# Moving the copy of the MLA keys and values from VectorE to ScalarE, with the rotary work put ahead of it

### Which function is being tuned?

```python
def mla_branch(c_q, c_kv, k_rope, q_norm_g, w_q_up, kv_norm_g, w_kv_up, cos, sin):
    B, S, _ = c_q.shape
    q = (rms_norm(c_q, q_norm_g) @ w_q_up).reshape(B, S, MLA_HEADS, MLA_NOPE_DIM + MLA_ROPE_DIM)
    kv = (rms_norm(c_kv, kv_norm_g) @ w_kv_up).reshape(B, S, MLA_HEADS, MLA_NOPE_DIM + MLA_V_DIM)
    q_nope, q_rot = q[..., :MLA_NOPE_DIM], q[..., MLA_NOPE_DIM:]
    k_nope, v = kv[..., :MLA_NOPE_DIM], kv[..., MLA_NOPE_DIM:]
    q_rot = apply_rotary(q_rot, cos[:, None, :], sin[:, None, :])
    k_rot = apply_rotary(k_rope, cos, sin)
    k_rot = jnp.broadcast_to(k_rot[:, :, None, :], (B, S, MLA_HEADS, MLA_ROPE_DIM))
    q_full = jnp.concatenate([q_nope, q_rot], axis=-1)[:, :, :, None, :]
    k_full = jnp.concatenate([k_nope, k_rot], axis=-1)
    o = blocked_attention(q_full, k_full, v, (MLA_NOPE_DIM + MLA_ROPE_DIM) ** -0.5)
```

### What was edited?

ScalarE takes the eight copies of keys and values, each scaled by the row's norm, after the unit split that precedes them in its order; they raise `s_acc_free` as before. VectorE, instead of waiting for the key and value product, first rotates queries and rotary key, with no unit split between them, then splits one unit, writes the first tile's rotary key beside the keys, waits for ScalarE's four releases, writes the second tile's and raises `rows_ready`. The splits that stood between the rotations now follow it. TensorE's program is unchanged.

```diff
@@ ScalarE @@
-                run(linear(1, 2, 4))
+                c.done += 1
+                advance(c.done + 4)
+                c.done += 1
+                act.wait_ge(s_used, c.done)
+                act.wait_ge(s_rstd, c.sums)
+                KF = ZU[:, :, 768:1536].rearrange("p t (h d) -> p t h d", d=QK_MLA)
+                VM = ZU[:, :, 1536:2048]
+                for n in range(4):
+                    t, hf = n // 2, n % 2
+                    kv = ps[:, acc_bank(c.acc), :].rearrange("p (h a d) -> p h a d", h=4, a=2)
+                    f = rstd[:, N_LAT + 2 + t:N_LAT + 3 + t]
+                    nc.scalar.activation(KF[:, t, 4 * hf:4 * hf + 4, 0:NOPE], kv[:, :, 0, :], ACT.Copy, scale=f)
+                    nc.scalar.activation(VM[:, t, 256 * hf:256 * hf + 256].rearrange("p (h d) -> p h d", h=4),
+                                         kv[:, :, 1, :], ACT.Copy, scale=f).then_inc(s_acc_free, 1)
+                    c.acc += 1
+                advance(c.done + 4)
@@ VectorE @@
-                VM = ZU[:, :, 1536:2048]
-                c.done += 2
-                dve.wait_ge(s_used, c.done)
-                for n in range(4):
-                    t, hf = n // 2, n % 2
-                    kv = ps[:, acc_bank(c.acc), :].rearrange("p (h a d) -> p h a d", h=4, a=2)
-                    f = rstd[:, N_LAT + 2 + t:N_LAT + 3 + t]
-                    V.tensor_scalar(KF[:, t, 4 * hf:4 * hf + 4, 0:NOPE], kv[:, :, 0, :], f, None, ALU.mult)
-                    V.tensor_scalar(VM[:, t, 256 * hf:256 * hf + 256].rearrange("p (h d) -> p h d", h=4),
-                                    kv[:, :, 1, :], f, None, ALU.mult).then_inc(s_acc_free, 1)
-                    c.acc += 1
-                advance(c.done + 4)
...
                     link(rotate(lambda t: Q[:, t, :, NOPE:].rearrange("p h (a d) -> p h a d", a=2),
                                 lambda t: (Q[:, t, :, NOPE:NOPE + 16], Q[:, t, :, NOPE + 16:]), RC_M, RS_M, MLA_H, 16,
                                 (t,)))
-                    c.done += 1
-                    advance(c.done + 4)
                 link(rotate(lambda t: KR[:, t, :].rearrange("p (h a d) -> p h a d", h=1, a=2),
                             lambda t: (KR[:, t, 0:16].unsqueeze(1), KR[:, t, 16:32].unsqueeze(1)), RC_M, RS_M, 1, 16))
+                c.done += 2
+                advance(c.done + 3)
                 for t in range(NT):
+                    if t == 1:
+                        dve.wait_ge(s_acc_free, c.acc + 4)
                     ins = V.tensor_copy(KF[:, t, :, NOPE:], KR[:, t, :].unsqueeze(1).broadcast_to([P, MLA_H, ROT]))
                 rows_done(ins)
-                if L == 1:
+                c.acc += 4
+                for _ in range(2 + L):
+                    advance(c.done + 4)
                     c.done += 1
                 staged((0, 6)[L])
                 advance(c.done + 4)
```

### Where does the old version spend its time?

The page is one execution under the profiler, slowest core; times in us unless marked ns, Lnnn a source line. Parts: engine busy times, 40 slices in busy tenths (PEclk is TensorE's granted clock), DMA queues, the critical chain, the costliest instruction groups (busy, mean ns, idle before and its releaser), DMA issues.

```text
span 1919.7 us, 25973 instructions
## 1 busy us (share of the span) xinstructions
PE 1818.1 (95%) x8324; PEld 1445.3 (75%) x8324; DVE 1371.7 (71%) x1718; ACT 1100.8 (57%) x1628; POOL 174.3 (9%) x208
## 2 busy tenths in 40 slices
PE   8999999889999998999999889999999999999997
PEld 6777777767888786777777677777777777777775
DVE  5744676747545675457665678888888888888897
ACT  5454454435444454545444367777777777777775
POOL 2430003201000044000200010000000000000100
PEclk9999999999999998999999989999999999999999
DMA  8555525436555467353443489999999999999994
GB/s 272 188 183 212 176 89 164 163 123 208 176 197 178 146 205 258 108 175 102 140 164 132 145 288 363 363 366 361 361 365 363 363 362 363 365 362 360 359 370 170
DMA packets 309494, 470.55 MB, mean 245 GB/s; under 512 B 15632, under 2 KB 226448, under 8 KB 309424
## 3 DMA queue, kind: packets, MB, share of 16 engines
q1 hardware_dynamic: 296560, 422.84, 64.8%
q0 software_dynamic: 12720, 46.73, 7.0%
q10 hardware_dynamic: 144, 0.07, 0.0%
HBM read 441.79 MB, written 27.79 MB: 245 GB/s over the span
## 4 chain that ended last, share of the span: by engine, by line
PE 81%; DVE 8%; ACT 4%; issue 3%; DMA 2%; POOL 1%; DVEq 0%; ACTq 0%; POOLq 0%; SPq 0%
PE ps L1780 24%; PE ps L1782 23%; PE ps L1781 23%; PE ps L1915 4%; DVE w_lo L359 3%; PE ps L1942 2%; ACT w_hi L354 2%; PE ps L1930 1%; PE ps L1966 1%; PE ps L1865 1%; DVE hT_lo L1123 1%; DMA raw<-in_w_in_dram 1%; DMA raw<-in_mem_wo_dram 1%; PE ps L1803 1%; DMA ZU<-expert_outputs,idx 1%
## 5 line engine op out<-in xcount | busy, mean ns | idle before, releaser
L359 DVE TENSOR_TENSOR w_lo<-raw,w_hi 128x1024 fp32r<-128x1024 f32 (+1 forms) x630 | 749.7, 1226 | 198.0 <-ACT w_hi L354 190.2
L354 ACT ACTIVATE w_hi<-raw 128x1024 fp32r<-128x1024 f32 (+1 forms) x630 | 634.4, 1047 | 253.9 <-PE ps L1782 240.4
L1780 PE MATMUL ps<-w_hi,oT_hi 128*128 128x512 f32 (+1 forms) x840 | 339.6, 404 | 15.7 <-DVE oT_lo L1686 9.8
L1782 PE MATMUL ps<-w_hi,oT_lo 128*128 128x512 f32 (+1 forms) x840 | 328.3, 391 | 0.0
L1781 PE MATMUL ps<-w_lo,oT_hi 128*128 128x512 f32 (+1 forms) x840 | 327.3, 390 | 0.0
L1780 PE MATMUL ps<-w_hi,hT_hi 128*128 128x512 f32 (+1 forms) x752 | 301.0, 400 | 24.9 <-DVE hT_lo L1123 6.8
L1782 PE MATMUL ps<-w_hi,hT_lo 128*128 128x512 f32 (+1 forms) x752 | 294.4, 391 | 0.0
L1781 PE MATMUL ps<-w_lo,hT_hi 128*128 128x512 f32 (+1 forms) x752 | 293.9, 391 | 0.0
L359 DVE TENSOR_TENSOR w_lo<-raw_late,w_hi 128x1024 fp32r<-128x1024 f32 x176 | 207.5, 1221 | 22.8 <-ACT w_hi L354 22.8
L1780 PEld LDWEIGHTS ps<-w_hi,oT_hi 128*128 128x128 f32 x840 | 158.0, 188 | 65.6 <-issue 16.5
L1780 PEld LDWEIGHTS ps<-w_hi,hT_hi 128*128 128x128 f32 x752 | 142.3, 189 | 67.9 <-issue 12.5
(11 more groups left out here) (253 smaller groups left out, 1897.3 us busy)
## 6 DMA issues: line engine op xcount, KB each, us to landing
raw<-in_moe_w_gate_dram SPq DMA_DIRECT2D x128, 512.0 KB, 5.1
raw<-in_moe_w_up_dram SPq DMA_DIRECT2D x128, 512.0 KB, 6.8
raw<-in_moe_w_down_dram SPq DMA_DIRECT2D x96, 512.0 KB, 5.5
raw_late<-in_moe_w_down_dram SPq DMA_DIRECT2D x80, 512.0 KB, 5.2
raw<-in_w_in_dram SPq DMA_DIRECT2D x72, 512.0 KB, 4.6
raw_late<-in_moe_w_gate_dram SPq DMA_DIRECT2D x48, 512.0 KB, 5.7
raw_late<-in_moe_w_up_dram SPq DMA_DIRECT2D x48, 512.0 KB, 7.1
raw<-in_mem_wkv_dram SPq DMA_DIRECT2D x32, 512.0 KB, 4.4
```

The lines of the kernel that those rows point to most:

```text
L354: nc.scalar.activation(w_hi[:, hi_slot(us), 0:w], raw_of(us), ACT.Copy).then_inc(s_hi, 1)
L359: nc.vector.tensor_tensor(w_lo[:, hi_slot(us), 0:w], raw_of(us), w_hi[:, hi_slot(us), 0:w].bitcast(f32), ALU.subtract).then_inc(s_lo, 1)
L1780: T.matmul(out, a_hi, b_hi, start=start, stop=False)
L1782: return T.matmul(out, a_lo, b_hi, start=False, stop=stop)
```

### How long did it take before?

| what | value |
|---|---|
| time, median of 3 runs | 1927.73 us (1927.14 to 1930.56) |
| the profiled execution | 1922.38 us, span 1919.7 us |
| TensorE busy | 1818.1 us (95%) |
| VectorE busy | 1371.7 us (71%) |
| ScalarE busy | 1100.8 us (57%) |
| share of the chain that ended last | PE 81%, DVE 8%, ACT 4%, issue 3%, DMA 2% |
| ScalarE, one 128x256 result read from PSUM (L743, mean) | 472 ns |
| zero rows stored by GpSimd's queue, 4096 KB each, to landing | 20.4 us |

### What was predicted before the run?

It took TensorE's path, idle while waiting for VectorE, as the bound. Idle time of 8.5 us plus 1.7 us of clock made about 10.2 us, of which 9.5 was kept: 1927.7 to 1918.2 us, range 1915.5 to 1922.5.

### Did it help?

About level: a run takes 0.31% less time than it did.

The changed kernel took 1920.26 us (median of 12; 1917.93 to 1924.01), the kernel before 1927.02 us beside it: ratio 0.9969, 95% interval 0.9954 to 0.9984, or 6.0 us less (3.1 to 8.9). In a second comparison the ratio was 0.9946 (0.9924 to 0.9967), 10.4 us less.

The account below looks back on a forecast made before the run.

Parts of the forecast that it names:

- The two waits vanish, 8.5 us.: Before the transposes, TensorE's idle times of 7.18 us in layer 1 and 1.28 us in layer 0 should both vanish.
- ScalarE's copies end last, and the row some 4 us before TensorE's last fill.: Layer 1: eight copies end near 726, the last rotary copy about 726.5, some 4 us before TensorE's last fill ends.
- The clock gives 1.7 us in layer 1.: First transpose to first scores, layer 1: without idle time, 5.89 us as in layer 0 instead of 7.59 us.
- small losses: Allowance for shared memory access and queueing on ScalarE, for which the gain of about 10.2 us was cut to 9.5.
- Moved splits still arrive before TensorE wants their units.: Weight splits moved later on VectorE should still be in time, since the transposes lie between; no loss was given.
- The sum.: Total gain on TensorE's path: 8.5 us of idle time plus 1.7 us of clock, about 10.2 us, 9.5 kept.
- The other side, an earlier zero store colliding with weight loads.: GpSimd's earlier zero store holds TensorE about 10 us in each layer, giving 1938 us; chance of slower 0.04.

### Why was the prediction right in its direction and in the end of the waits, and which steps it missed or mis-sized?

The main cause of the measured outcome, stated outright: between the key and value product and the release of TensorE's transposes, VectorE did one long row of work: eight copies, four weight splits, the rotations and the rotary key's copies, 15.3 us in layer 1. TensorE waited 7.18 us in layer 1 and 1.28 us in layer 0 for its end. The change starts the rotations before the product ends, puts three of the four splits behind the release and the copies on ScalarE; the row is 7.0 us long and both waits are gone. The order is the larger part: with it changed alone, and all copies left on VectorE, the row took 10.9 us, layer 1's wait fell to 1.34 us and the kernel's ratio to the one before was 0.996 (0.994 to 0.998). With the copies moved to ScalarE alone the wait stayed at 6.88 us. Within the order, by VectorE's timeline, the splits put behind the release took 4.0 us off the row in layer 1 and the rotations 1.2 us; no run has one without the other.

- **The two waits vanish, 8.5 us.** Right: the transposes start straight behind TensorE's last fill, the filler multiplication ahead of them, in both layers. But the prediction named only the rotations' move and the copies' move for it. The splits behind the release, the largest piece of the order in layer 1, it mentioned as work that still comes in time, not as a gain. By the time from first key and value product to first scores the order is worth 6.82 us, the copies alone 0.56 us, both 7.98 us.
- **ScalarE's copies end last, and the row some 4 us before TensorE's last fill.** This held in layer 0, where VectorE waited 1.43 us for the copies. In layer 1 the copies ended 3.07 us behind the product and VectorE's own rotations 5.26 us behind it, and the row ended at 726.08, 2.7 us before the fill's end at 728.78, which the late split below had put off.
- **The clock gives 1.7 us in layer 1.** The mechanism was right: the granted clock of the transposes went from 0.64, a mix of the two levels of 1.2 and 2.4 GHz, to 1.00, which is 2.4 GHz throughout, and filling the wait in the old kernel with multiplications of zeros brought the same 1.00 and 5.84 us instead of 7.59 us. But the changed kernel's transposes took 734.97 - 728.62 = 6.35 us, not 5.89 us. The end of the last fill lets ScalarE begin a weight split of 1.06 us, the transposes now begin at the same moment, and TensorE waits 0.76 us for ScalarE's first copy where it waited 0.25 us; layer 0 lost the same, 6.34 us against 5.89 us. The keys and values on ScalarE are not the reason: with the order changed alone layer 0 had the same 0.76 us. Nearly half a microsecond in each layer was mis-sized: it was covered only by a lump for "small losses".
- **"Moved splits still arrive before TensorE wants their units."** This step failed. In layer 1 one split stood behind all rotations and ended at 725.64, and TensorE waited 1.28 us for it. The rotations took 724.34 - 716.16 = 8.18 us there, with GpSimd at work beside them, against 72.97 - 69.12 = 3.85 us in layer 0. With that split put between the two tiles' rotations the wait was gone, and layer 1 was 1.56 us shorter.
- **The sum.** The two waits gave 8.46 us, the shorter transposes of layer 1 gave 7.59 - 6.35 = 1.24 us, layer 0's longer ones took 0.45 us and the split 1.28 us: 7.97 us, against the 7.98 us seen (layer by layer it is 0.12 us off, and the two differences cancel). The prediction had 10.2 us and kept 9.5; the 2.2 us too much are the split's wait and ScalarE's two.
- **Measured 6.0 us (3.1 to 8.9), in a second comparison 10.4 us.** The local 7.98 us lie in both intervals. That the second comparison comes nearer to the predicted 9.5 us is luck. The rest is the clock elsewhere: executions of the kernel before in that second comparison ranged from 1919.5 us at a mean granted clock of 0.984 to 1932.2 us at 0.979. In the first pair of traces the changed kernel was 10.15 us ahead at the first scores of layer 1 and 4.5 us ahead at the same scores some 130 us later (871.88 us before, 867.37 us after), with lower-clock stretches between (745 to 870 us: 0.99 before, 0.93 after); the second trace of the same changed kernel had 0.96 there and ended 3.9 us sooner. The Trainium skill, "TensorE: Matmul & The Clock Gate", Part 1, says that the gate follows how busy the array has recently been and that the same kernel runs a different number of matmuls at the low clock at its start from run to run; here, in mid-kernel, the two traces differ likewise (0.93 and 0.96).
- **The other side, an earlier zero store colliding with weight loads.** It did not come. GpSimd issued the store at 742.56 us instead of 746.20 us, but 7.59 us behind the first scores instead of 1.08 us. It took 21.0 us to landing, against 20.4 us before, the 512 KB loads of the input projection 4.7 us in both, those of the branches 7.3 us against 6.9 us, and TensorE's list of waits between 705 and 800 us has no DMA in it.

### What carries over to other kernels?

When an engine waits for a product and then does a row of work, look first for the part of the row that does not need the product, and do that during the wait, and for the part that the reader of the row does not need, and put that behind the release; here the second was worth about as much as the first in layer 0 and more in layer 1. Moving work to another engine is the smaller step and can even hold up what that engine feeds. Work moved ahead also stands in front of everything later in that engine's order, so compare each later item's end with the moment its reader is free. Where a change is worth less than the scatter of the clock, compare the time between two matched instructions, which repeated here within 0.04 us, and not the spans.

### What did the runs show of the hardware that was not expected?

VectorE's element-wise products of two tensors in SBUF can slow down while GpSimd works: the rotation's product of 128x256 took 0.41 us in layer 0 of the changed kernel, with GpSimd idle, and 0.43 to 1.10 us in layer 1, with GpSimd busy for 7.29 of 8 us; one of 128x32 took up to 1.13 instead of 0.19 us. Not every GpSimd instruction does it: in the kernel before the same product took 0.43 us in layer 1 within one GpSimd instruction on 128x10. Copies out of PSUM did not slow down: in the kernel before VectorE's 128x256 copies took 0.48 us in layer 1, with GpSimd busy for 2.99 of 3.30 us, and 0.47 us in layer 0, with GpSimd idle. No run takes GpSimd's work away, so that it is the cause is read from these rows and not tested. The Trainium skill, "SBUF — State Buffer", section "Who interferes with whom", says that a VectorE instruction with two inputs in SBUF contends with a GpSimd instruction that reads SBUF, and that one with at most one SBUF input outside the two-port modes does not; the traces agree (1.10 us against 0.41 us, and 0.48 us against 0.47 us).

ScalarE's eight 128x256 copies took 0.47 to 0.52 us each but overlapped, one every 0.36 us: 722.15 - 719.12 = 3.03 us for all, where eight times 472 ns are 3.8 us.
